# Keys and compressed tokens turned by 128-column transposes, from copies with exchanged groups that GpSimd makes

### Which function is being tuned?

```python
def compress_blocks(kv, pe, w1, w2):          # kv (B,S,G,D), G = 2, D = 64
    n_c = (S - CMP_BLOCK) // CMP_STRIDE + 1   # 15 tokens out of blocks of 32, stride 16
    idx = jnp.arange(n_c)[:, None] * CMP_STRIDE + jnp.arange(CMP_BLOCK)[None, :]
    blk = kv[:, idx] + pe[None, None, :, None, :]
    blk = blk.transpose(0, 1, 3, 2, 4).reshape(B, n_c, G, CMP_BLOCK * D)
    return jax.nn.gelu(blk @ w1) @ w2

s_h = jnp.einsum('bqhd,bsd->bqhs', qi, k_i)               # index scores, D = 32, 8 heads
logits = jnp.einsum('bqhd,bqkd->bqhk', qa, k_sel) * scale + bias      # attention A, 8 heads
logit_c = jnp.einsum('bqgrd,bcgd->bqgrc', qb, kc_cmp) * scale + bias_c  # attention B, 2 groups of 4 heads
logit_s = jnp.einsum('bqgrd,bgqkd->bgqrk', qb, k_sel) * scale + bias_s
```

### What was edited?

`flip64`, a multiplication with the identity for each 64-column key and each half, gives way to `flip128`, which transposes 128 columns at once. On `front` itself it turns both groups, group 0 into the lower half of the partitions and group 1 into the upper. For the other two pairings GpSimd copies the 128 columns with the groups exchanged into `dup`, a part of the buffer `kvm` that is free by then; the shared key of attention A is copied twice side by side and the index key four times. Whoever reads the second group's keys in the lower half, or the first group's in the upper, finds them in the exchanged half of the bank. The turn of the compressed tokens is split: the plain one before piece 2 of a unit, the exchanged one before piece 3.

```diff
+X_KC, X_VC, X_KA, X_KI, X_KS, X_KW = (P * n for n in range(6))
+        dup = kvm[:, 0:2 * 768]
@@ gpsimd
+            def copied(dst, src, step, n):
+                s_, d_ = both(front, W_FRONT, src, 1), both(dup, 768, dst, P)
+                nc.gpsimd.tensor_copy(d_.rearrange("p t (z n) -> p t z n", n=n),
+                                      bass.AP(s_.tensor, s_.offset, [s_.ap[0], s_.ap[1], [step, P // n], [1, n]]))\
+                    .then_inc(s_dup, 1)
+            pool.wait_ge(s_gact, emptied(G0["front"] + 1, "act"))
+            copied(X_KC, C_KC + HD, -HD, HD)
+            copied(X_VC, C_VC + HD, -HD, HD)
+            pool.wait_ge(s_gact, emptied(G0["front"] + 2, "act"))
+            copied(X_KA, C_KA, 0, HD)
+            copied(X_KI, C_KI, 0, 32)
+            copied(X_KS, C_KS + HD, -HD, HD)
+            pool.wait_ge(s_gact, emptied(G0["front_rest"], "act"))
+            copied(X_KW, C_KW + HD, -HD, HD)
@@ vector, x2_assemble
-                        src = ps[64 * par:64 * par + 64, 5 + n, S * g + par:S * g + par + 1]
+                        z = S * (g ^ par)
+                        src = ps[64 * par:64 * par + 64, 5 + n, z + par:z + par + 1]
@@ tensor
-            def flip64(b, col, src_col, n=64, copies=2):
+            def flip128(b, col, src, cols, src_col):
                 for T in range(2):
-                    for q in range(copies):
-                        ins = MM(ps[n * q:n * q + n, b, col + P * T:col + P * T + P],
-                                 tok(front, W_FRONT, T)[:, src_col:src_col + n], ident[:, :], start=True, stop=True)
+                    ins = nc.tensor.transpose(bank(b, col + P * T, col + P * T + P),
+                                              src[:, cols * T + src_col:cols * T + src_col + P], ident[:, :])
@@ cmp_flips
                 for n in range(2):
-                    for g in range(2):
-                        ins = flip64(5 + n, S * g, (C_KC, C_VC)[n] + HD * g)
-                    ins.then_inc(s_x2t, 1)
+                    flip128(5 + n, 0, front, W_FRONT, (C_KC, C_VC)[n])
+            def cmp_flips_exchanged():
+                for n in range(2):
+                    pe.wait_ge(s_dup, n + 1)
+                    flip128(5 + n, S, dup, 768, (X_KC, X_VC)[n]).then_inc(s_x2t, 1)
@@ keys
-                flip64(b, 0, col)
-                flip64(b, S, col + HD).then_inc(s_qk, 1)
+                flip128(b, 0, front, W_FRONT, col)
+                pe.wait_ge(s_dup, copied)
+                flip128(b, S, dup, 768, exchanged).then_inc(s_qk, 1)
@@ index_inputs
-                flip64(5, 0, C_KA)
-                flip64(5, S, C_KI, n=32, copies=4).then_inc(s_qk, 1)
+                pe.wait_ge(s_dup, 4)
+                flip128(5, 0, dup, 768, X_KA)
+                flip128(5, S, dup, 768, X_KI).then_inc(s_qk, 1)
@@ front
-                    before={... (2, 0): {2: cmp_flips}}
+                    before={... (2, 0): {2: cmp_flips, 3: cmp_flips_exchanged}}
@@ pair_logits
-                        k_ = TT[64 * e:64 * e + 64, S * u["k"]:S * u["k"] + hi - lo]
+                        k0 = S * u["k"][e]
+                        k_ = TT[64 * e:64 * e + 64, k0:k0 + hi - lo]
```

More of the change, by code:

```diff
@@ L204, in build @@
         s_fin, s_fin1, s_fin2 = sem("final_rows"), sem("last_rows_dve"), sem("last_rows_act")
+        s_dup = sem("keys_copied")
         s_last, s_xadd, s_xg = sem("last_products"), sem("last_added"), sem("last_times_gamma")
@@ L2018, in queries, with keys @@
                 two_chunks(b, lambda c, T: tok(front, W_FRONT, T)[:, col + P * c:col + P * c + P])
-            def keys(b, col):
-                flip64(b, 0, col)
-                flip64(b, S, col + HD).then_inc(s_qk, 1)
+            def keys(b, col, exchanged, copied):
+                flip128(b, 0, front, W_FRONT, col)
+                pe.wait_ge(s_dup, copied)
+                flip128(b, S, dup, 768, exchanged).then_inc(s_qk, 1)
             def index_inputs():
@@ L2095, in _ @@
                     block_unit(U0["front"] + 2 * b + q, 0, q, G0["front"] + b, AH,
-                               before={(0, 0): {2: x_flips("b_down", 1)}, (2, 0): {2: cmp_flips}}.get((b, q)),
+                               before={(0, 0): {2: x_flips("b_down", 1)}, (2, 0): {2: cmp_flips, 3: cmp_flips_exchanged}}.get((b, q)),
                                need=normed("mix2") if b == 0 else None)
@@ L2120, in _ @@
             pe.wait_ge(s_rl, 8)
-            keys(4, C_KS)
+            keys(4, C_KS, X_KS, 5)
             front_a_piece(6)
@@ L2124, in _ @@
             front_a_piece(7)
-            keys(7, C_KW)
+            keys(7, C_KW, X_KW, 6)
             pe.wait_ge(s_idr, 1)
@@ L2296 @@
     CAUSAL_PAIRS += [
-        {"head": _h, "bias": 8 + _h, "gate": 8 + _h, "sel": False, "cmp": True, "q": 4, "k": 12 + _h // 4,
+        {"head": _h, "bias": 8 + _h, "gate": 8 + _h, "sel": False, "cmp": True, "q": 4,
+         "k": (12 + _h // 4, 13 - _h // 4),
          "v": C_VS + HD * (_h // 4), "out": _out, "first": True, "last": False, "end": None},
-        {"head": _h, "bias": 8 + _h, "gate": 16 + _h, "sel": False, "cmp": False, "q": 4, "k": 14 + _h // 4,
+        {"head": _h, "bias": 8 + _h, "gate": 16 + _h, "sel": False, "cmp": False, "q": 4,
+         "k": (14 + _h // 4, 15 - _h // 4),
          "v": C_VW + HD * (_h // 4), "out": _out, "first": False, "last": True, "end": (_out, 4 + _h // 2)}]
@@ L2302 @@
     _out = O0["dsa"] + _h // 2
-    CAUSAL_PAIRS.append({"head": _h, "bias": _h, "gate": None, "sel": True, "cmp": False, "q": 0, "k": 10, "v": C_VA,
+    CAUSAL_PAIRS.append({"head": _h, "bias": _h, "gate": None, "sel": True, "cmp": False, "q": 0, "k": (10, 10), "v": C_VA,
                          "out": _out, "first": True, "last": True, "end": (_out, _h // 2)})
```

### Where does the old version spend its time?

One profiled execution on the slowest core, in us unless ns is written; L12 is line 12 of the kernel. 1 busy time (PEld: TensorE's weight loads), 2 busy tenths in 40 slices (PEclk: granted clock), 3 DMA queues, 4 the chain that ended last, 5 costly groups with the idle time before them and its releaser, 6 DMA issues.

```text
span 982.2 us, 12479 instructions
## 1 busy us (share of the span) xinstructions
PE 968.5 (99%) x4836; PEld 779.4 (79%) x4836; DVE 576.8 (59%) x854; ACT 494.8 (50%) x689; POOL 5.7 (1%) x13
## 2 busy tenths in 40 slices
PE   9999999999999999999999999999999999999996
PEld 7878888888888877788888878877677888888885
DVE  6554765655455464856556338598764675546434
ACT  6654644434344674644444347557665454445332
POOL 0000000000000000000000001000000000000000
PEclk9999999999999999999999999999999999999998
DMA  9715554554545411555555549532323565455551
GB/s 353 235 45 196 185 197 171 182 203 172 183 176 198 161 54 67 192 176 197 183 176 212 190 171 329 195 123 92 124 86 129 171 206 179 171 174 194 201 180 44
DMA packets 25926, 168.79 MB, mean 172 GB/s; under 512 B 2792, under 2 KB 3798, under 8 KB 6679
## 3 DMA queue, kind: packets, MB, share of 16 engines
q1 hardware_dynamic: 24412, 163.46, 47.3%
q0 software_dynamic: 1232, 4.57, 1.2%
q10 hardware_dynamic: 235, 0.11, 0.0%
HBM read 167.05 MB, written 1.08 MB: 171 GB/s over the span
## 4 chain that ended last, share of the span: by engine, by line
PE 96%; DVE 2%; ACT 1%; DMA 0%; issue 0%; DVEq 0%; ACTq 0%
PE ps L1463 80%; PE ps L1579 2%; PE ps L2143 1%; PE ps L1808 1%; PE ps L2154 1%; PE ps L2173 1%; PE ps L2255 1%; PE ps L1878 1%; PE ps L1700 1%; PE ps L1691 1%; PE ps L1539 1%; PE ps L1966 1%; PE ps L1595 1%; DMA raw<-in_b_gu 0%; PE ps L1663 0%; DVE w_both L888 0%
## 5 line engine op out<-in xcount | busy, mean ns | idle before, releaser
L888 DVE TENSOR_TENSOR w_both<-raw,w_both 128x2048 fp32r<-128x2048 f32 x149 | 339.8, 2286 | 200.1 <-ACT w_both L413 200.1
L1463 PE MATMUL ps<-w_both,a_hi 128*128 128x512 f32 (+1 forms) x1504 | 405.8, 391 | 0.5
L413 ACT ACTIVATE w_both<-raw 128x2048 fp32r<-128x2048 f32 x149 | 284.5, 1917 | 180.1 <-DMA raw<-in_down 43.8
L1463 PEld LDWEIGHTS ps<-w_both,a_hi 128*128 128x128 f32 x1504 | 275.4, 188 | 59.2 <-issue 5.8
L1463 PE MATMUL ps<-w_both,a_lo 128*128 128x512 f32 (+1 forms) x752 | 230.2, 387 | 0.0
L1463 PEld LDWEIGHTS ps<-w_both,a_lo 128*128 128x128 f32 x752 | 140.6, 188 | 29.5
L1463 PE MATMUL ps<-w_both,h_hi 128*128 128x512 f32 x576 | 158.4, 396 | 0.0
L1463 PEld LDWEIGHTS ps<-w_both,h_hi 128*128 128x128 f32 x576 | 107.5, 188 | 25.7
L1463 PE MATMUL ps<-w_both,h_lo 128*128 128x512 f32 x288 | 90.5, 395 | 0.0
L1463 PE MATMUL ps<-w_both,m_hi 128*128 128x512 f32 x256 | 72.4, 405 | 1.9 <-DVE w_both L888 1.9
L591 ACT ACTIVATE mlp_a<-ps,tiny 128x256 f32<-128x256 f32 x44 | 18.5, 471 | 98.9 <-PE ps L1463 98.9
(11 more groups left out here) (251 smaller groups left out, 716.1 us busy)
## 6 DMA issues: line engine op xcount, KB each, us to landing
raw<-in_a_gu SPq DMA_DIRECT2D x22, 1024.0 KB, 4.8
raw<-in_b_gu SPq DMA_DIRECT2D x22, 1024.0 KB, 4.8
raw<-in_up SPq DMA_DIRECT2D x16, 1024.0 KB, 4.8
raw<-in_down SPq DMA_DIRECT2D x16, 1024.0 KB, 4.8
raw<-in_a_down SPq DMA_DIRECT2D x11, 1024.0 KB, 4.7
raw<-in_b_down SPq DMA_DIRECT2D x11, 1024.0 KB, 4.7
raw<-in_front SPq DMA_DIRECT2D x8, 1024.0 KB, 4.9
raw<-in_gates SPq DMA_DIRECT2D x8, 1024.0 KB, 4.8
```

The costliest lines, as they stand in the source:

```text
L413: A_(ring(w_hi, us)[:, 0:n], ring(raw, us)[:, 0:n], ACT.Copy).then_inc(s_hi, 1)
L888: V.tensor_tensor(ring(w_lo, us)[:, 0:n], ring(raw, us)[:, 0:n], ring(w_hi, us)[:, 0:n].bitcast(fp32), ALU.subtract).then_inc(s_lo, 1)
L1463: ins = MM(ps[:, b + T, 0:wd], chT(parts[ap_], c, T), wp[wp_][:, off:off + wd], start=(c == first and pn == 0), stop=(c == last and pn == 2))
```

### How fast was the old version?

| what | value |
|---|---|
| time, median of 3 runs | 984.01 us (981.95 to 984.11) |
| the profiled execution's own time | 984.02 us |
| its span | 982.2 us |
| mean granted clock of TensorE | 0.996 |
| TensorE busy | 968.5 us (99%), 4836 matmul records |
| VectorE busy | 576.8 us (59%) |
| ScalarE busy | 494.8 us (50%) |
| GpSimd busy | 5.7 us (1%), 13 instructions |
| chain of waits | PE 96%, DVE 2%, ACT 1% |
| records of `flip64` (L1966) | 88, from 614.3 to 658.0 us |

### Faster or slower?

New time over old: 0.9970, so close to no change.

| what | before | after |
|---|---|---|
| median of the 9 runs made side by side | 982.21 us (981.58 to 984.11) | 980.69 us (978.92 to 981.13) |
| ratio | | 0.9970, 95% interval 0.9962 to 0.9979 |
| the profiled execution's own time | 984.02 us | 980.69 us |
| its span | 982.2 us | 978.9 us |
| TensorE busy, matmul records | 968.5 us, 4836 | 964.2 us, 4768 |

The kernel is faster by 0.30%, about 2.9 us. The executions of either kernel lie in two clusters some 2 us apart (981.6 to 982.2 and 984.0 to 984.1 before; 978.9 to 979.5 and 980.7 to 981.1 after), and the two medians come from opposite ones while both profiled executions are of the upper one; so the difference of the medians, 1.5 us, is not the change's, and the ratio is used.

What follows compares the result with a forecast made beforehand. The prediction took TensorE to bound the kernel: 5.12 us of old turns go and 2.65 us of new transposes come, saving about 2.5 us. It forecast 981.5 us, 0.26% less, with a range from 979.9 to 984.2 us.

Steps and rivals of the forecast that it cites:

- TensorE's queue sets the end: Whole kernel: TensorE, busy 99% of the span, bounds it, so time taken out of its queue comes off the end.
- 20 turns at 0.13 us each, 2.65 us: TensorE's new 128-column transposes: priced from four index-query transposes taking 0.53 us, 2.65 us for all 20.
- the 5.12 us: TensorE time held by the 44 old identity products: 1.90 us tokens, 1.03 us each key set, 1.16 us index inputs.
- the gross saving: TensorE's turns: time of the 44 old turns less that of the 20 new transposes, about 2.5 us.
- GpSimd's copies come too late: First copy some 4 us late at the tokens' turn: TensorE idles 3 to 4 us more, ending at about 985.5 us.
- VectorE get the compressed tokens about a microsecond later: After the tokens' turn: VectorE gets them about a microsecond later, but is splitting weights until 616.95 us anyway.
- unless a new wait takes its place: TensorE's queue: saved time reaches the end unless a new wait arises; the one examined was for GpSimd's copies, 3.4 us allowed.
- within 0.3%: Whole kernel's time: the case of a change of at most 0.3% either way, given chance 0.60.
- a saving of 3.2 us by closer packing: TensorE's 20 transposes: if they pack as closely as in longer groups, the saving is 3.2 us; no chance given.
- The split of the tokens' turn in two: Compressed tokens' turn on TensorE: splitting might cost a further half microsecond, leaving a saving near 2.0 us; no chance given.

### Why the change gained what it did, and why the prediction fell short

**The main cause.** The change makes the kernel 0.30% faster (ratio 0.9970, 0.9962 to 0.9979; about 2.9 us) because TensorE, which bounds the kernel, is held 3.52 us less by the turns of keys and tokens and the steps into and out of them; 0.50 us of that go into a new wait on VectorE. Most of it is the single pass: with the 128-column turns made in two passes, and all else as in the changed kernel, the turns took 4.16 us instead of 1.84, and TensorE's path from ahead of the turns to the logits of the first pair of heads was 1.2 us shorter than before instead of 3.0.

**What bounds the kernel.** That TensorE's queue sets the end was right: what it saves shows in the time, and the stage after it keeps the lead (3.47 us at the first pair's logits, 3.40 us at the product 78 us later, 0.45 us of it from ahead of the change).

**The price of a turn, the step that failed.** The prediction set 20 turns at 0.13 us each, 2.65 us, from four transposes that took 0.53 us ahead of narrow turns. They took 0.092 us each, 1.84 us: the term was 0.8 us too large. The four transposes it was read from take 627.61 to 628.05 = 0.44 us in the changed kernel, where wide turns follow; 0.09 us of the 0.53 were the step from wide work to narrow work, which the change itself removes. So the price of what comes was read from a row that held a cost of what goes. Over 20 turns that is 0.45 us of the 0.8; the rest is that these four took 0.11 us each even so, and the four behind them 0.09, which no run explains.

**The steps between wide and narrow work.** The same cost was left out on the other side. TensorE's weight loads in the kernel before (`LDWEIGHTS`), at the first keys, begin with a gap of 0.36 us and leave one of 0.17 ahead of the next wide load; at the index inputs there is a gap of 0.17 also between the turns of 64 and those of 32 columns, and one of 0.20 at the end:

```profile
629.63 0.42 PEld L1966 LDWEIGHTS ps<-ident,front 128*64 128x64 f32 x8 [0.17 <-issue]
630.22 0.38 PEld L1966 LDWEIGHTS ps<-ident,front 128*32 128x32 f32 x16 [0.17 <-issue]
630.79 0.52 PEld L1463 LDWEIGHTS ps<-w_both,a_hi 128*128 128x128 f32 x4 [0.20 <-issue]
...
650.35 0.42 PEld L1463 LDWEIGHTS ps<-w_both,a_lo 128*128 128x128 f32 x2
651.13 0.85 PEld L1966 LDWEIGHTS ps<-ident,front 128*64 128x64 f32 x16 [0.36 <-issue]
652.15 0.76 PEld L1463 LDWEIGHTS ps<-w_both,a_hi 128*128 128x128 f32 x4 [0.17 <-issue]
```

and after, at the first keys, with no gap but the 0.05 us at the start:

```profile
647.95 0.41 PEld L1486 LDWEIGHTS ps<-w_both,a_lo 128*128 128x128 f32 x2
648.41 0.37 PEld L1988 LDWEIGHTS ps<-ident,front 128*128 128x128 f32 x2
648.74 0.25 PEld L1988 LDWEIGHTS ps<-ident,kvm 128*128 128x128 f32 x2
648.96 0.76 PEld L1486 LDWEIGHTS ps<-w_both,a_hi 128*128 128x128 f32 x4
```

The exit gap lay within the 5.12 us that the prediction took away from what the 44 narrow turns held. The entry costs 0.09 us by starts (0.55 us from the last `a_lo` group to the keys' turns before, 0.46 after) and was in no term. With 0.8 us too much for what comes and about 0.3 us for three entries, the gross saving was put at 2.5 us where it was 3.5.

**The passes themselves.** In the kernel before, sixteen 64-column records took 0.85 us of weight loads, 0.053 us each, and a 128-column pass takes 0.10 us; so going wide saves next to no pass time. The 1.2 us that the wide turns saved in two passes fit the vanished steps between the widths: four exits (0.17, 0.20, 0.17 and 0.17 us), the step from 64 to 32 columns (0.17) and three entries of 0.09 us make 1.15 us. This is a sum of gaps; no run took the steps away one by one. That two narrow turns into different halves ran side by side is seen when they are parted: with the narrow turns kept, the lower halves turned first in one pass and the upper ones behind them in two, the eight records of the upper turns took as long (1.02 us) as all sixteen had, and the kernel was slower by 0.33% (0.21 to 0.46). With the two kinds alternating it was slower by 0.51% (0.34 to 0.68). Upper turns behind lower ones with both in two passes were not run. The Trainium skill, "TensorE: Matmul & The Clock Gate", Part 3, says that small matmuls in different tiles of the array run concurrently, and gives 2.38 times the speed for three tiles of 32 columns; the traces here agree in kind, with 0.053 us a record side by side against 0.106 (0.85 us of weight loads for eight) apart, twice the speed for two tiles of 64. The Trainium skill, "TensorEngine Tiling (Array Packing)", under Restrictions, says that column tiling excludes the transpose mode for fp32 input; the runs agree as far as they go, since narrow one-pass turns cost 0.13 us each and gained nothing from being narrow. A one-pass turn into the upper half by itself was not tried. That is what the copies with exchanged groups are for: they let every turn be wide, and so in one pass.

**The wait that was feared, and the one that came.** The prediction saw one danger, that GpSimd's copies come too late. The first two took 0.45 us each, the next three 0.36, and they were there 2.4 us before TensorE asked; the last, recorded with 1.84 us, was there 20 us before. Added to the kernel before with nobody reading them, the six copies changed its time by -0.01% (-0.12 to +0.10) and VectorE's 2048-wide subtraction by 1 ns in 2287. The prediction also had VectorE get the compressed tokens about a microsecond later, harmlessly: the exchanged turn ended 0.34 us later on TensorE's own path (2.41 us behind the embeddings' transpose, 2.07 before), and VectorE took the tokens right behind its weights, as before. The wait that came was another: TensorE's path to the logits of the first pair is 0.50 us longer at its end, because VectorE has the compressed scores ready only 2.39 us earlier than before, while TensorE is there 3.97 us earlier. The prediction wrote "unless a new wait takes its place" but feared it from GpSimd alone, and looked at VectorE only for the tokens; VectorE's queue in that stretch, busy at least 90% of a slice of 24.5 us in the profile of before, was the place to look. With one top-k step of VectorE's (1.3 us) moved behind the scores the first wait vanished, so it is VectorE's; but by the third pair's logits TensorE stood exactly where it does in the changed kernel. With a step from behind the scores moved to the fifth pair, the first wait stayed (0.43 us) and the kernel's time was that of the changed one (ratio 0.9969 to the kernel before). Whether an earlier start of the scores and less work behind them would together remove the loss was not run.

**The sum and the chances.** Forecast: 5.12 - 2.65 = 2.5 us, 0.26%, and so "within 0.3%" as the likeliest case. By the traces: 3.5 - 0.5 = 3.0 us, by the times 2.9. Two misses, +1.0 us in the saving and -0.5 us for the wait, half cancel, and the rest carried the result to the bound of 0.3%. That the forecast came as near as it did is luck to that extent: a wait that it did not see took back half of what it had missed. The alternative that the prediction itself named, a saving of 3.2 us by closer packing, which is 0.096 us a turn, had about the true price (0.092); the entries were missing there too. The split of the tokens' turn in two, feared at half a microsecond, cost 0.09 us: the two parts took 1.13 us less than the one before, and TensorE was 1.04 us further ahead behind them.

### What carries over to other kernels?

Read the price of an instruction from a group whose neighbours are like those it will have, since a step between wide and narrow products costs 0.09 us on the way in and 0.17 us on the way out here, together more than two wide passes of 0.10 us. Before you replace half of a set of narrow products with something cheaper, see whether the halves run side by side: taking one out then saves nothing and the change of kind is paid. And where TensorE gets ahead, ask which engine's queue was just in time for it; a wait that was removed by order alone came back within two pairs of heads here.

### What did the runs show of the hardware?

Narrow two-pass products that alternate with narrow one-pass transposes cost 0.59 us a pair, of which 0.17 us is a gap in the weight loads ahead of each transpose; this was not expected at all, and why the gap arises is open.

The two clusters of times go with the granted clock of TensorE: in the nine executions of the changed kernel its mean is 0.995 or 0.996 in the five slower ones and 0.997 or 0.998 in the four faster. The stretches of the profiled execution of before, which is of the upper cluster (columns: stretch, its length, busy time of each engine, granted clock, DMA share, GB/s):

```profile
750.00:755.00 5.00, 3.07 (x14) 2.22 (x13) 5.00 (x4) 1.15 (x1) 0.00 (x0) 1.00 0.60 210
755.00:758.40 3.40, 3.40 (x10) 2.63 (x9) 1.30 (x1) 0.00 (x0) 0.00 (x0) 0.50 0.00 0
```

and those of the kernel before with the copies added, 982.13 us and of the lower cluster:

```profile
750.00:755.00 5.00, 3.07 (x14) 2.24 (x13) 5.00 (x4) 0.87 (x1) 0.00 (x0) 1.00 0.58 210
755.00:758.40 3.40, 3.40 (x17) 2.81 (x16) 2.39 (x3) 0.00 (x0) 0.00 (x0) 1.00 0.00 0
```

For 3.4 us TensorE is granted 0.50 of its clock, 1.2 GHz of 2.4, and makes 10 products where it else makes 17. In both executions it had stood idle for 1.93 us just before, waiting for VectorE's `w_both`, so the idle time alone does not decide it, and what does is open. Half of 3.4 us is 1.7 us, an estimate of the work lost in it, which accounts for most of the 2 us between the clusters. The profiled execution of the changed kernel has such a stretch too, about 3 us earlier.
